# A decoder layer on 8 cores: one prefix tile and the late tables are loaded behind earlier weight slabs

### Which function is being tuned?

```python
xp = layer_norm(x_prompt, ln0_w, ln0_b); xs = layer_norm(x_sample, ln0_w, ln0_b)
mkv = mem_prompt @ w_mem_kv                        # memory keys and values of the prompt
proj = x @ lw['w_in']                              # split into sq, sk, sv, hq, hf, hi, hg, mq, gates
o_sw = window_attention(sq, sk, sv, cache, sinks)  # window 128, with position bias
o_h, s_fin = hgrn2_chunkwise(q_h, k_h, v_h, logf, s0)   # gated linear recurrence over all tokens before
o_m = memory_attention(mq, mem_k, mem_v)           # 256 memory tokens
mix = g0 * (o_sw @ w_up_sw) + g1 * (o_h @ w_up_hg) + g2 * (o_m @ w_up_mx)
h = layer_norm(ALPHA * x + mix @ w_o, ln1_w, ln1_b)
y = layer_norm(ALPHA * h + (silu(h @ w_gate) * (h @ w_up)) @ w_ffn_out, ln2_w, ln2_b)
```

### Which lines change?

The fourth prefix tile (64 rows, 256 KB) is issued behind slab 4 instead of slab 7, and the four groups of late loads (window bias tables; window caches and the valid row; memory caches of the sample sequence; level masks, norm row and recurrent state) behind slabs 6, 7, 8 and 9 instead of 12, 13, 14 and 15. The loads, their queue and their destinations stay the same.

```diff
 MORE_FROM = [16, 16, 32, 32]
 WARM_UP = 6
-PREV_AFTER = (1, 2, 3, 7)
-LATE_AFTER = 12
+PREV_AFTER = (1, 2, 3, 4)
+LATE_AFTER = 6
```

### What does the profiler show before the change?

The page is one execution under the profiler, slowest core; times in us unless marked ns, Lnnn a source line. Parts: engine busy times, 40 slices in busy tenths (PEclk is TensorE's granted clock), DMA queues, the critical chain, the costliest instruction groups (busy, mean ns, idle before and its releaser), DMA issues.

```text
span 358.4 us, 4107 instructions; the slowest of 8 cores (354.0 to 358.4 us)
## 1 busy us (share of the span) xinstructions
PE 319.5 (89%) x1560; PEld 217.2 (61%) x1560; DVE 280.9 (78%) x278; ACT 186.6 (52%) x195; POOL 56.0 (16%) x69
## 2 busy tenths in 40 slices
PE   8965997978999999999933999999899999999991
PEld 3765763945787878766612655555556666666660
DVE  1467969799679995047950898999899999999936
ACT  2336456566342132057820528856658686778720
POOL 1000000580000000069997000000110000000000
PEclk9888798996999999999995899999899999999997
DMA  6999078889000094179994379999999999999601
GB/s 117 320 360 343 16 263 240 278 271 310 18 2 0 2 287 181 33 236 321 294 334 141 117 221 311 332 341 339 371 279 347 308 331 350 343 345 347 253 0 33
DMA packets 14155, 83.64 MB, mean 233 GB/s; under 512 B 1745, under 2 KB 2991, under 8 KB 5048
## 3 DMA queue, kind: packets, MB, share of 16 engines
q1 hardware_dynamic: 12920, 80.23, 67.8%
q0 software_dynamic: 784, 2.04, 2.0%
q10 hardware_dynamic: 432, 1.11, 1.3%
HBM read 82.36 MB, written 1.15 MB: 233 GB/s over the span
## 4 chain that ended last, share of the span: by engine, by line
PE 57%; DVE 16%; POOL 11%; DMA 7%; ACT 5%; issue 4%; SPq 0%; DVEq 0%; ACTq 0%; POOLq 0%
PE bank L453 17%; PE bank L454 16%; PE bank L455 16%; DVE w_lo L1204 7%; DMA w_raw<-in_weights 5%; POOL decay_out L902 3%; ACT w_hi L923 3%; POOL decay_in L906 3%; DMA prev_rows<-in_x_prev 2%; POOL decayed_q L890 2%; POOL decayed_k L891 2%; PE bank L738 1%; DVE bn_stats L1133 1%; PE bank L574 1%; DVE prev_rows L1147 1%
## 5 line engine op out<-in xcount | busy, mean ns | idle before, releaser
L1204 DVE TENSOR_TENSOR w_lo<-w_raw,w_hi 128x2048 fp32r<-128x2048 f32 (+1 forms) x72 | 164.4, 2318 | 30.4 <-ACT w_hi L923 29.3
L923 ACT ACTIVATE w_hi<-w_raw 128x2048 fp32r<-128x2048 f32 (+1 forms) x73 | 134.7, 1886 | 18.3 <-DMA w_raw<-in_weights 16.4
L453 PE MATMUL bank<-w_hi,own_lo 128*72 128x512 f32 (+1 forms) x104 | 43.1, 414 | 4.4 <-issue 4.4
L454 PE MATMUL bank<-w_lo,own_hi 128*72 128x512 f32 (+1 forms) x104 | 42.0, 404 | 0.0
L455 PE MATMUL bank<-w_hi,own_hi 128*72 128x512 f32 (+1 forms) x104 | 42.0, 404 | 0.0
L453 PE MATMUL bank<-w_hi,h_lo 128*72 128x512 f32 x88 | 35.6, 405 | 0.5 <-DVE w_lo L1204 0.5
L454 PE MATMUL bank<-w_lo,h_hi 128*72 128x512 f32 x88 | 35.2, 400 | 0.0
L455 PE MATMUL bank<-w_hi,h_hi 128*72 128x512 f32 x88 | 35.1, 399 | 0.0
L453 PEld LDWEIGHTS bank<-w_hi,own_lo 128*72 128x72 f32 x104 | 15.7, 151 | 14.6 <-issue 4.5
L455 PEld LDWEIGHTS bank<-w_hi,own_hi 128*72 128x72 f32 x104 | 15.6, 150 | 9.7 <-issue 2.1
L454 PEld LDWEIGHTS bank<-w_lo,own_hi 128*72 128x72 f32 x104 | 15.8, 152 | 8.5 <-issue 1.5
(11 more groups left out here) (285 smaller groups left out, 582.6 us busy)
## 6 DMA issues: line engine op xcount, KB each, us to landing
w_raw<-in_weights SPq DMA_DIRECT2D x71, 1024.0 KB, 10.4
prev_rows<-in_x_prev SPq DMA_DIRECT2D x3, 512.0 KB, 18.1
mem_raw<-in_mem_T ACTq DMA_DIRECT2D x2, 512.0 KB, 8.6
w_raw<-in_weights SPq DMA_DIRECT2D x2, 512.0 KB, 10.7
ln_w_rows<-in_ln_w POOLq DMA_DIRECT2D x2, 288.0 KB, 5.0
ln_b_rows<-in_ln_b POOLq DMA_DIRECT2D x2, 288.0 KB, 6.1
sample_mem_kT<-in_mem_kT_s SPq DMA_DIRECT2D x1, 512.0 KB, 9.1
sample_mem_v<-in_mem_v_s SPq DMA_DIRECT2D x1, 512.0 KB, 11.0
```

The lines of the kernel that those rows point to most:

```text
L453: pe.matmul(out, al, bh, start=start, stop=False, skip_group_check=True)
L454: pe.matmul(out, ah, bl, start=False, stop=False, skip_group_check=True)
L923: return act.activation(dst, src, ACT.Copy)
L1204: dve.tensor_tensor(WL[SLOT[u]][:, k, :], RAW[SLOT[u]][:, k, :], f32(WH[u % NHI][:, k, :]), ALU.subtract).then_inc(w_lo, 1)
```

### How fast was the old version?

| what | value |
|---|---|
| time, median of 3 runs (range) | 360.88 us (360.18 to 362.5) |
| profiled execution: its time / span of the slowest core | 361.0 us / 358.4 us |
| spans of the 8 cores | 354.0 to 358.4 us |
| granted TensorE clock, mean of a core | 0.936 to 0.953 |
| busy: PE / DVE / ACT / POOL | 319.5 / 280.9 / 186.6 / 56.0 us |
| HBM read, mean rate | 82.36 MB, 233 GB/s |
| slab load (1024 KB), median from issue to landing | 10.4 us |
| `prev_rows` loads, 512 KB (the first three) | 18.1 us |
| `sample_mem_kT` / `sample_mem_v` loads, 512 KB each | 9.1 / 11.0 us |
| chain of waits: PE 57%, DVE 16%, POOL 11%, DMA 7%, ACT 5%, issue 4% | share of the span |

### What was predicted before the run?

The prediction took the in-order ScalarE and VectorE chain of the first 80 us, stopped by late loads, as the bound: 360.9 + 1.0 = 361.9 us, with the 1.07 us gain swallowed by late slab 9; predicted 361.8 us, range 358.4 to 364.6.

### What happened to the run time?

Run time went up by 0.86%.

The changed kernel took 363.87 us (median of 4, 363.39 to 364.9) against 360.61 us for the kernel before on the same chips: ratio 1.0086, 95% interval 1.005 to 1.0123. It is about 3.1 us slower. In some executions of a kernel the cores of one die run at a lower clock and the launch takes 10 us or more longer; all times and ratios here are of the other executions. The profiled execution took 364.9 us; its slowest core spanned 363.1 us.

What follows compares the result with a forecast made beforehand.

Steps and rivals of the forecast that it cites:

- The early tile gains ScalarE's 1.07 us wait: Before the split of slab 6: the wait for the fourth prefix tile goes, ScalarE gains 1.07 us, TensorE's 2.68 us gap shrinks equally.
- The bias tables behind slab 6 fall into an empty queue: Behind slab 6 the load queue was empty for a stretch, so the bias tables loaded there were given no cost.
- Slab 9 lands 3.5 to 4.1 us later: At slab 9: 1.15 MB more ahead of it in the queue, so VectorE's rest ends 3 us later, near 66.4 us.
- The price per byte: Load rate for the bytes ahead of slab 9: 283 GB/s, or 325 GB/s for a fully busy queue, giving 3.5 to 4.1 us.
- the 1.17 and 0.88 us that VectorE idles next are slack: After slab 9's rest: VectorE's next two idle times absorb part of the 3 us delay, leaving about 1 us of loss.
- The rival: GpSimd's norm moves onto slab 10's rest: GpSimd's norm of tile 1 shifts 3 us, costing another 2.7 us, 364.6 us; no own chance, slower by over 1% 0.16.

### Why was the prediction right on the direction and the slab, and short on the price?

The main cause: the late loads, above all 1.5 MB of caches and masks that no engine waited for when they came some 27 us later, stand in the one load queue ahead of two weight slabs, 9 and 10, that are needed at about 56 and 62 us. With the late loads put back behind slabs 12 to 15 and the early tile kept, the kernel took 358.41 us, ratio 0.9948; with both parts of the change 363.87 us, ratio 1.0086. The late loads thus cost about 5 us, and the early tile alone gains 1.9. (The split of a slab is ScalarE's rounding of it, its rest is VectorE's low part; the prefix tiles are numbered 0 to 3.)

- *The early tile gains ScalarE's 1.07 us wait.* Right: from the own rows to the norm of tile 0 the cores take 17.98 us in place of 18.96 (medians). The gap of TensorE behind it shrank from 2.68 to 1.81 us, nearly by as much.
- *The bias tables behind slab 6 fall into an empty queue.* Right: ScalarE waits for no slab before slab 8, and for that one 0.83 us at most on the cores.
- *Slab 9 lands 3.5 to 4.1 us later, its split moves to about 62.2 us and VectorE's rest of it ends near 66.4 us.* Right on the core that the forecast was made from: 61.91 us, and 63.85 + 2.29 = 66.14 us. The price per byte came from a window with the same queue, and held: the DMA share went from 0.87 to 0.99 at 296 GB/s. That the times agree so well is in part luck: this core's last step on its own rows came at 31.79 us in place of 33.08, and counted from that step the split moved by 4.8 us. On three of the eight cores it began at 57.1 to 57.3 us, within the 55.2 to 58.4 us of before.
- *Of the 3 us, the 1.17 and 0.88 us that VectorE idles next are slack, so about 1 us is left.* This step failed. The rest of slab 9 ended 2.8 us late (66.14 against 63.37 us) and the 1.17 us idle was indeed taken up. But the second idle time did not shrink: it grew from 0.88 to 1.47 us, because it ends with slab 10's split, and slab 10 stands behind the masks as well, 434 KB more. The forecast had put bytes ahead of slab 9 alone and did not count those ahead of slab 10, for which ScalarE now waited 2.45 us on this core and up to 6.06 us on others. Slab 10's rest then took 4.25 us in place of 3.65, with GpSimd's norm of tile 1 pushed onto it. So it ended at 73.92 us, 2.7 us after the 71.20 of the kernel before, not 1.0 (counted from the own rows, 4.0 us). Over the cores the stretch from the norm of tile 0 to that of tile 2 grew by 4.4 us against the gain of 1.0 us ahead of it, a net 3.4 us where 1.0 was forecast; the time moved by 3.1 us.
- *The rival: GpSimd's norm moves onto slab 10's rest, another 2.7 us.* It occurred, but its part is small here, 0.6 us of the 2.7 that the rest ended late. With the memory caches issued behind slab 9 that rest ran clear of GpSimd in 2.29 us, and the kernel was still slower than before (ratio 1.0054). This rival had set the upper end of the range, 364.6 us; that the 363.87 us lie inside it is luck, since what filled the room was slab 10.

Two runs show that neither slab is the whole of it. With only slab 10 late (memory caches issued behind slab 9 instead of slab 8) the stretch from the norm of tile 0 to that of tile 2 is 3.1 us longer than before; with the masks alone moved back behind slab 15, slab 9 late and slab 10 in time on five of eight cores, 3.2 us; with both late 4.4 us. Moving the same 1,024 KB from ahead of slab 9 to behind it moved the start of slab 9's split from 61.91 to 58.42 us and left slab 10's where it was (67.72 and 68.14 us): a load waits for the bytes ahead of it in the queue. On this the trace agrees with the Trainium skill, page "DMA: Bandwidth & Descriptors", section "Queues, rings and completion order", which says that each DMA engine takes a ring's descriptors in order.

Not settled: why the early tile alone gives 1.9 us when its wait is 1.07 us. Of the rest, 0.4 us lies in the stretch up to tile 2 and 0.6 us behind GpSimd's decay levels, where a core takes about 200.0 or about 201.2 us. The two times differ in TensorE's clock (last section); with the tile alone one core of eight took the longer one, before four. What decides between them stays open.

### What carries over to other kernels?

When loads move forward in a queue, list every load behind them, not only the one that was already waited for, and add the bytes ahead of each; a short idle time further on is slack only if what ends it is not itself behind the same bytes. Move early what something waits for (256 KB here; with that alone the kernel was 1.9 us faster) and leave late what nothing waits for: no engine waited for the late loads when they were issued at 65 to 80 us, and they cost about 5 us when they came earlier, the memory caches and masks at 48 to 53 us. A DMA queue that is not full over the whole span (230 GB/s on average) can be full just where it matters (share 0.99 from 52 to 68 us). The share alone does not show the loss: with the early tile alone it is 0.99 there as well. What stands ahead of the slab that is needed next decides.

### What did the runs show of the hardware?

VectorE's rest of a slab, which reads two tensors in SBUF, and GpSimd's norm step, which reads SBUF too, do not share: one stands still until the other's instruction ends. In the changed kernel slab 10's rest, issued at 69.67 us, took 4.25 us; GpSimd's instruction ran to 69.40 + 2.38 = 71.78 us, which leaves 73.92 - 71.78 = 2.14 us of work for VectorE, close to the 2.29 us that the same instruction takes when GpSimd is idle. With the masks moved back it went the other way round for GpSimd's second instruction: VectorE's rest came first (67.94 + 3.22 = 71.16 us), and GpSimd's instruction took 4.30 in place of 2.38 us. The Trainium skill, page "SBUF — State Buffer", section "Who interferes with whom", calls it an exclusive lock, with issue order deciding who blocks; these rows agree. Not every pair of instructions blocks: VectorE's `prev_lo` at 66.79 us, which reads one tensor in a matmul bank and one in SBUF, took its usual 1.41 us (1.42 before) beside GpSimd's instruction of 66.96 us.

TensorE's clock at the same place: after the idle 2.68 us of the kernel before, a matmul of 128x512 took 0.67 us and the granted clock of 52 to 62 us was 0.83, a mean of both levels; after 1.81 us idle it took 0.42 us and the clock stayed at 1.00, the level of 2.4 GHz. The changed kernel's TensorE thus reached the transposes of tile 0 at 60.64 us (64.0 us before), but then stood idle for 3.8 us up to 68.3 us, behind slab 9's rest, and ran at the lower level, 1.2 GHz, after that:

```profile
68.31 0.58 PE L453 MATMUL bank<-w_hi,prev_lo 128*128 128x256 f32 x1 [3.82 <-DVEq L1179]
68.69 0.41 PE L454 MATMUL bank<-w_lo,prev_hi 128*128 128x256 f32 x1
```

The granted clock of 68 to 72 us was 0.50; the same matmuls took 0.28 us before. The length of one idle time does not tell the level: on the same core a matmul of 128x512 took 0.67 us at 85.96 us after 1.83 us idle, which followed 1.87 us of transposes and another 1.64 us idle.

The clock also makes the two times of the last stretch. In every trace TensorE is idle for 11.8 us behind the start of the decay levels and starts again at the lower level. In the 10 us from 40 us behind that start, the granted clock is 0.85 to 0.88 on the 22 cores, of the 48 in six traces, that take 199.7 to 200.3 us, and 0.72 to 0.76 on the 26 that take 201.0 to 201.6 us. The runs do not show what makes a core's clock rise earlier.
